# Sample values in fp32 column tiles, and all three products of the first token tiles from the first input part

**Trace summary.** How to read it: one execution, slowest core, us unless ns; L and a number is a source line. 1 busy time by engine, 2 the same in 40 slices (tenths; PEclk the granted TensorE clock), 3 DMA queues, 4 the chain that set the end, 5 groups by cost and what they waited for, 6 DMA issues and landing times.

```text
span 268.6 us, 4719 instructions; the slowest of 8 cores (266.4 to 268.6 us)
## 1 busy us (share of the span) xinstructions
PE 256.0 (95%) x2034; PEld 241.9 (90%) x2034; DVE 83.5 (31%) x183; ACT 66.0 (25%) x127; POOL 27.4 (10%) x42
## 2 busy tenths in 40 slices
PE   6799999999999999999999999999999999999980
PEld 6577779999989888998999999999999999998970
DVE  0699417215534335018114111110000000206156
ACT  3795117013314335323113111110000000003150
POOL 2245000000920000020700000000000000000003
PEclk9799999999999999999999999999999999999996
DMA  6998469996634629999999999999999993000002
GB/s 125 329 301 248 151 189 278 331 321 163 184 116 153 192 86 268 314 315 344 334 331 336 309 309 337 321 340 324 350 315 303 342 331 138 0 2 0 2 0 81
DMA packets 21812, 61.87 MB, mean 230 GB/s; under 512 B 4064, under 2 KB 6496, under 8 KB 21536
## 3 DMA queue, kind: packets, MB, share of 16 engines
q1 hardware_dynamic: 21504, 61.34, 71.7%
q10 hardware_dynamic: 288, 0.23, 0.2%
HBM read 60.30 MB, written 1.26 MB: 229 GB/s over the span
## 4 chain that ended last, share of the span: by engine, by line
PE 92%; DVE 3%; DMA 2%; ACT 1%; issue 0%; SPq 0%; DVEq 0%; ACTq 0%
PE ps L606 33%; PE ps L733 21%; PE ps L489 6%; PE ps L413 4%; PE ps L454 4%; PE ps L415 4%; PE ps L414 4%; PE ps L451 4%; PE ps L460 3%; DMA x_raw<-x_t 2%; PE ps L518 2%; PE ps L548 2%; PE ps L533 1%; DVE rs L1056 1%; PE ps L671 1%; DVE yg L910 1%
## 5 line engine op out<-in xcount | busy, mean ns | idle before, releaser
L606 PE MATMUL ps<-xg,w_raw 128*128 128x132 f32 x512 | 58.0, 277 | 0.4 <-DVE xg L913 0.4
L606 PEld LDWEIGHTS ps<-xg,w_raw 128*128 128x128 f32 x512 | 57.8, 190 | 0.6 <-DVE xg L913 0.6
L733 PE MATMUL ps<-hid,w_raw 128*128 128x132 f32 x512 | 57.8, 276 | 0.0
L733 PEld LDWEIGHTS ps<-hid,w_raw 128*128 128x128 f32 x512 | 57.7, 190 | 0.0
L413 PE MATMUL ps<-xs,w_part 128*128 128x336 f32 x64 | 21.1, 330 | 0.0
L415 PE MATMUL ps<-xs,w_part 128*128 128x336 f32 x64 | 20.3, 317 | 0.0
L414 PE MATMUL ps<-xs,w_part 128*128 128x336 f32 x64 | 20.3, 317 | 0.0
L1117 POOL TENSOR_TENSOR yg<-yg,rs 128x528 f32<-128x528 f32 (+1 forms) x3 | 3.8, 1268 | 142.0 <-DVE rs L1056 128.6
L860 ACT ACTIVATE sq<-ps 128x396 f32<-128x396 f32 (+1 forms) x8 | 3.1, 390 | 61.3 <-PE ps L733 55.4
L1090 DVE SCALAR_TENSOR_TENSOR hr<-ps,rf 128x264 f32<-128x264 f32 x16 | 6.7, 432 | 35.5 <-PE ps L606 35.3
L489 PE MATMUL ps<-xg_own,w_raw 128*128 128x132 f32 (+1 forms) x128 | 16.3, 290 | 0.0
(11 more groups left out here) (120 smaller groups left out, 286.4 us busy)
## 6 DMA issues: line engine op xcount, KB each, us to landing
w_raw<-w_stream SPq DMA_DIRECT2D x97, 512.0 KB, 15.1
bias<-bias_p SPq DMA_DIRECT2D x8, 320.0 KB, 3.1
x_raw<-x_t SPq DMA_DIRECT2D x7, 346.0 KB, 10.7
kc<-cache_k SPq DMA_DIRECT2D x1, 1024.0 KB, 9.2
vc<-cache_v SPq DMA_DIRECT2D x1, 1024.0 KB, 12.3
xa<-x_t SPq DMA_DIRECT2D x1, 528.0 KB, 15.2
w_raw<-w_stream SPq DMA_DIRECT2D x2, 256.0 KB, 5.4
inv<-inv_n SPq DMA_DIRECT2D x1, 296.0 KB, 13.0
```

What stands on the lines that cost most here:

```text
L606: mm = pe.matmul(out, w[:, k, :], right(k), start=(first and k == ks[0]), stop=(last and k == ks[-1]), skip_group_check=shared)
L733: mm = pe.matmul(out_at(1, m), w[:, k, :], hid[:, f, :], start=(f == 0), stop=(f == FT - 1))
```

**Timings so far.**

| what | value |
|---|---|
| median of 3 runs | 271.52 us (270.34 to 272.06) |
| the profiled execution, device time | 270.44 us |
| its longest span (core 7) | 268.6 us |
| what lies around the span | 1.8 us |
| spans of the 8 cores | 266.4 to 268.6 us |
| PE busy, of the span | 95% |
| DVE, ACT, POOL busy | 31%, 25%, 10% |

**Task.**

```python
h = rmsnorm(x, g_mix_pre)
qkvu = jnp.einsum("btd,de->bte", h, w_in)
v = qkvu[..., 2 * D_ATTN:3 * D_ATTN].reshape(B, T, N_HEADS, HEAD_DIM)
...
vb = jnp.concatenate([cache_v.astype(v.dtype), v], axis=1)[:, None]
...
pr = jax.nn.softmax(s, axis=-1).astype(vb.dtype)
return jnp.einsum("bnqhk,bnkhd->bnqhd", pr, vb)
```

**Change tried.** Four things are edited.

1. **Sample values.** DVE makes xg_s, the 32 sample columns of x times gain in fp32 (one operation of 32 columns per k, in place of the copy of 64). PE multiplies them by the unsplit weights w_raw in fp32, in four column tiles: tile j has the 32 tokens as stationary operand, streams weight columns 128j to 128j+127, and writes PSUM partitions 32j to 32j+31. That is one call of `sample_values(k)` (4 fp32 matmuls) per k, in place of 2 fp32r matmuls. Calls 0 to 6 stand behind the high-by-high products, call 7 at the end. One ACT operation then scales all (vs, now 128 partitions by 128).
2. **First part.** For k = 0 all three products of token tiles 0 and 1 come from the first input part (a semaphore x_first_low is new); DVE does the low part of x in two pieces, and the low weights between them. The low weights have a place of their own (wv_part), as w_raw must stay whole. On ACT, k = 1 does its x ahead of its weights.
3. **Sample attention.** The last transpose becomes four fp32 matmuls of 32 by 32 on diagonal tiles, since vs lies on four partition quarters; the last weighing reads each quarter. pts is copied in one operation.
4. **Store.** vs_new is written by four DMAs on SP in place of one.

```diff
+            def sample_values(k):
+
+                pe.wait_ge(sample_gained, k + 1)
+                for j in range(PAIRS):
+                    dims = slice(D_ATTN * (k % 2) + P * j, D_ATTN * (k % 2) + P * (j + 1))
+                    mm = pe.matmul(ps[quarter_rows(j), KEY_TILES, 0:P], xg_s[:, k, :], w_raw[slot_of(W_V + k // 2)][:, dims], start=(k == 0), stop=(k == KT - 1))
+                return mm
...
                 if k == 0:
+                    t0 = FIRST_TILES
                     pe.wait_ge(x_first, 1)
-                for t in range(KEY_TILES):
-                    if t == (FIRST_TILES if k == 0 else 0):
-                        pe.wait_ge(x_high, k + 1)
+                    for t in range(t0):
+                        pe.matmul(ps[:, t, :], xs[:, k, 0, token_tile(t)], w_hi, start=True, stop=False)
+                    pe.wait_ge(x_first_low, 1)
+                    for t in range(t0):
+                        pe.matmul(ps[:, t, :], xs[:, k, 1, token_tile(t)], w_hi, start=False, stop=False)
+                    pe.wait_ge(wv_low, 1)
+                    for t in range(t0):
+                        pe.matmul(ps[:, t, :], xs[:, k, 0, token_tile(t)], w_lo, start=False, stop=False)
+                pe.wait_ge(x_high, k + 1)
+                for t in range(t0, KEY_TILES):
                     pe.matmul(ps[:, t, :], xs[:, k, 0, token_tile(t)], w_hi, start=first, stop=False)
+
+                if not last:
+                    sample_values(k)
                 pe.wait_ge(x_low, k + 1)
-                for t in range(KEY_TILES):
+                for t in range(t0, KEY_TILES):
                     pe.matmul(ps[:, t, :], xs[:, k, 1, token_tile(t)], w_hi, start=False, stop=False)
-
-                pe.wait_ge(xs_put, k + 1)
-                pe.matmul(ps[0:2 * DEC, KEY_TILES, :], xs_s[:, k, :], w_hi, start=first, stop=False)
...
-                mm = pe.matmul(ps[0:2 * DEC, KEY_TILES, :], xs_s[:, k, :], w_lo, start=False, stop=last)
+                if last:
+                    mm = sample_values(k)
...
-                pe.transpose(turned(CACHE, KEYS)[0:DEC, :], prob_s[:, CACHE:SKEYS], ident[:, :]).then_inc(ts_mm, 1)
+                for j in range(PAIRS):
+                    mine = quarter_rows(j)
+                    mm = pe.matmul(turned(CACHE, SKEYS)[mine, :], prob_s[mine, CACHE:SKEYS], ident[mine, mine], start=True, stop=True)
+                mm.then_inc(ts_mm, 1)
...
-            copy(vs_low[0:DEC, :], ps[DEC:2 * DEC, KEY_TILES, :]).then_inc(vs_turned, 1)
+            times(vs[:, :], ps[:, KEY_TILES, 0:P], rt[:, KEY_TILES:KEY_TILES + 1]).then_inc(vs_put, 1)
...
-            sp.dma_start(vs_new, vs[0:DEC, :]).then_inc(v_out, 16)
+            for j in range(PAIRS):
+                sp.dma_start(vs_new[:, P * j:P * (j + 1)], vs[quarter_rows(j), :]).then_inc(v_out, 16)
```

More of the change, by code:

```diff
@@ L168, in build @@
     v_all = late("v_all", [KEY_TILES, D_ATTN])
-    vs = late("vs", [D_ATTN])
-    vs_low = late("vs_low", [D_ATTN])
+    vs = late("vs", [P])
     bias = [late(f"bias{s}", [KEYS]) for s in range(2)]
@@ L173, in build @@
     xg_own = at("xg_own", [KT, U_COLS], ("late", o))
+    wv_part = at("wv_part", [KT, D_ATTN], ("late", o + 4 * KT * U_COLS), F32R)
     pt = late("pt", [KEY_TILES, 2, P])
@@ L181, in build @@
     mix = at("mix", [KT, OWN], ("own", 0))
-    xs_s = at("xs_s", [KT, 2 * DEC], ("sample", 0), F32R)
+    xg_s = at("xg_s", [KT, DEC], ("sample", 0))
     prob_s = at("prob_s", [SKEYS], ("sample", 0))
-    pts = at("pts", [S_TILES, P], ("sample", 4 * SKEYS))
+    pts = at("pts", [SKEYS], ("sample", 4 * SKEYS))
     weighed_s = at("weighed_s", [P], ("sample", 0))
@@ L575, in sample_weigh @@
                 for i in range(S_TILES):
-                    n = P if i < S_TILES - 1 else DEC
                     for j in range(PAIRS):
-                        dims = slice(P * j, P * (j + 1))
-                        v = vc[:, i, dims] if i < S_TILES - 1 else vs[0:DEC, dims]
-                        mm = pe.matmul(ps[quarter_rows(j), 5, 0:P], pts[0:n, i, quarter_rows(j)], v, start=(i == 0), stop=(i == S_TILES - 1))
+                        mine = quarter_rows(j)
+                        if i < S_TILES - 1:
+                            turn, v = pts[:, P * i + DEC * j:P * i + DEC * (j + 1)], vc[:, i, P * j:P * (j + 1)]
+                        else:
+                            turn, v = pts[mine, CACHE:SKEYS], vs[mine, :]
+                        mm = pe.matmul(ps[mine, 5, 0:P], turn, v, start=(i == 0), stop=(i == S_TILES - 1))
                 mm.then_inc(pvs_mm, 1)
@@ L941, in _ @@
             dve.wait_ge(const_made, 5)
-            for t in range(KEY_TILES + 1):
-                n, lo = (P, C_KEYS + P * t) if t < KEY_TILES else (DEC, C_SAMPLE)
-                dve.tensor_tensor_reduce(out=diagonal[0:n, t, 0:n], in0=rb[0:n, lo:lo + n], in1=ident[0:n, 0:n], scale=1.0, scalar=0.0,
-                                         op0=ALU.mult, op1=ALU.add, accum_out=rt[0:n, t:t + 1]).then_inc(in_diag, 1)
+            for t in range(KEY_TILES):
+                lo = C_KEYS + P * t
+                dve.tensor_tensor_reduce(out=diagonal[:, t, :], in0=rb[:, lo:lo + P], in1=ident[:, :], scale=1.0, scalar=0.0,
+                                         op0=ALU.mult, op1=ALU.add, accum_out=rt[:, t:t + 1]).then_inc(in_diag, 1)
+            dve.tensor_tensor_reduce(out=diagonal[:, KEY_TILES, :].rearrange("p (j n) -> p j n", j=PAIRS),
+                                     in0=rb[:, C_SAMPLE:XC].unsqueeze(1).to_broadcast([P, PAIRS, DEC]),
+                                     in1=ident[:, :].rearrange("p (j n) -> p j n", j=PAIRS), scale=1.0, scalar=0.0,
+                                     op0=ALU.mult, op1=ALU.add, accum_out=rt[:, KEY_TILES:KEY_TILES + 1]).then_inc(in_diag, 1)
             dve.wait_ge(in_diag, KEY_TILES + 1)
-            dve.reciprocal(rt[:, 0:KEY_TILES], rt[:, 0:KEY_TILES]).then_inc(in_inv, 1)
-            dve.reciprocal(rt[0:DEC, KEY_TILES:KEY_TILES + 1], rt[0:DEC, KEY_TILES:KEY_TILES + 1]).then_inc(in_inv, 1)
+            dve.reciprocal(rt[:, :], rt[:, :]).then_inc(in_inv, 1)
             dve.reciprocal(rb[:, :], rb[:, :]).then_inc(in_inv, 1)
-            dve.wait_ge(in_inv, 3)
-            def sample_values():
-                dve.wait_ge(vs_turned, 1)
-                add(vs_low[0:DEC, :], vs_low[0:DEC, :], ps[0:DEC, KEY_TILES, :]).then_inc(vs_sum, 1)
-                dve.wait_ge(vs_sum, 1)
-                dve.tensor_scalar(vs[0:DEC, :], vs_low[0:DEC, :], rt[0:DEC, KEY_TILES:KEY_TILES + 1], 1.0, ALU.mult, ALU.mult).then_inc(vs_put, 1)
+            dve.wait_ge(in_inv, 2)
             def keys_put(j, c):
```

59 lines of the change are left out of this document (36 added, 23 removed).

**Effect.** About level: a run takes 0.43% less time than it did.

| | before | after |
|---|---|---|
| median, all runs on the same chips | 271.1 us (269.98 to 272.4, 22 runs) | 269.93 us (269.18 to 273.76, 22 runs) |
| the profiled execution's longest span | 268.6 us (core 7) | 268.0 us (core 2) |
| its shortest | 266.4 us | 266.8 us |

The ratio is 0.9957, with a 95% interval of 0.9946 to 0.9969: 1.2 us faster, less than half a percent, and clear of noise with this many runs. The forecast was 0.7 us faster.

The account below looks back on a forecast made before the run. PE's instruction stream was taken as the bound. Core 6, the slowest: 11.05 + 29.68 + 226.7 + 0.4, plus 0.1, gives 267.9 against 268.6, -0.7 us; median 270.8, range 269.1 to 272.4 us (8 in 10).

Parts of the forecast that it names:

- three sums: When k = 1 starts, what the stretch from there to the keys costs, and what is added to the block behind.
- The block behind: Everything from the keys' first matmul to the end: rigid 226.6 to 226.7 us, plus 0.4 for the small transposes.
- The stretch: From k = 1's first matmul to the keys' first: 29.68 us, 0.96 longer, with seven sample calls at 0.60.
- the lower sum of the rows: One sample call's cost from trace rows: 0.226 array time plus steps of 0.10, 0.11 and 0.10, together 0.54 us.
- the open load: Upper bound of a sample call: its first load, at most 0.11 us, is not hidden.
- the upper bound of 0.71: Sample call's highest cost, us: first load in the open and a wait for the whole matmul ahead (0.16).
- The start of k = 1: End of k = 0: core 7 at 10.96, 2.3 us earlier; core 6 at 11.05, 0.9 earlier, becoming the last.
- my signs of a wrong forecast: Call under 0.35 or over 0.8; PE waiting for DVE's low parts, xg_s in the value stage, or pair 1's keys.
- the first rival: PE's clock still falls, core 7 at 8.28 or core 6 at 11.05: 271.9 to 272.3 us; 0.27 with late weights.
- The cheap and the dear call: Rivals: steps hidden, call 0.23, about 268.1 us, chance 0.09; or call 1.2 us, time 275.0, chance 0.07.
- The first part does nothing: Rival: DVE's low part or first weights late, start gives 0.9 or less: +0.5, 272.0 us; 0.27 with clock.

Follow-up runs that it names:

- the pairs: Changed kernel with two sample calls back to back at every odd k instead of one at every k: 269.48 us against 270.79 before, ratio 0.9961.
- the doubled calls: Changed kernel with every sample call's matmuls issued twice in a row: 271.88 us, span 270.1, in one execution.
- the sample calls alone: Changed kernel without its first part, sample calls in column tiles kept: 272.5 us against 270.79 before, ratio 1.0066.
- the filler: Kernel before plus four idle 512-column matmuls behind the two early ones, nothing moved: 270.07 us against 271.12, ratio 0.9977.
- the first part alone: Kernel before with only the change's first part, sample values left in two fp32r matmuls per k: ratio 0.994; on another chip 0.9935.
- the two halves alone: The sample calls alone (ratio 1.0066) and the first part alone (ratio 0.994), each against the kernel before.

**Why the prediction was right.**

**The forecast.** Faster by 0.7, measured 1.2 (0.8 to 1.5 by the interval), within 1%, and inside the range. The longest span of the profiled executions fell by 0.6, where the sum had 0.7. The forecast rested on three sums.

**The block behind: right.** 227.0 was foreseen, 226.9 to 227.2 measured. The transposes cost 0.2, not 0.4; the other 0.1 is the step behind the last call, which I had counted in the stretch.

**The stretch: right in mechanism, too high in size.** 29.68 foreseen, 29.3 to 29.4 measured, against 28.7 before. A call costs 0.54 to 0.59 where 0.60 was taken, near the lower sum of the rows (0.54); the open load and the full wait for the matmul ahead of it, which made the upper bound of 0.71, are not there. That each call pays for its steps in and out is shown by the pairs (0.77 for two) and by the doubled calls (0.21 for each more).

**The start of k = 1: right in direction, wrong in which core and why.** The prediction named core 6 at 11.05, bound by the second half of the first weights, and put core 7 at 10.96. PE's rows name ACT's split of the weights (L774) on six cores of eight, at 10.85 to 11.54. But only on cores 0, 1 and 5 does ACT in turn wait for the weights; they land at another time in each execution and on each core, and ACT starts on them up to 0.45 us later than the 10.41 that I took. On cores 4 and 7 ACT waits for x of k = 1, at 9.64 and 9.76 where I had 9.07, and splits the weights straight behind it; on core 3 its row does not tell. And the last core, 2, was late for another reason, below. I had also taken the six early matmuls to cost nothing; on five cores they wait for DVE's low parts and take some 0.3 us more than a stream, which core 7 hides in its wait for ACT. A wait for the low parts was one of my signs of a wrong forecast; it was seen, and small. The latest start gained 1.5, not 2.2. That the forecast of the span came out to 0.1 is therefore luck in part: the start gained 0.7 less than foreseen, the stretch lost 0.3 to 0.4 less and the block 0.1 less. (From 8.28 on the kernel before has 13 matmuls and two sample ones in k = 0, not 15 and two; no sum uses that.)

**The clock: the first rival was wrong for this kernel.** In its profile no core falls in the first part, where three did in before and three with the sample calls alone; the filler, which moves no work, took the falls away as well. It is so in the other runs too: by the mark of 0.988, 181 of 488 cores fell in 61 runs of the kernel before on the three chips of the experiments, none of 168 in the changed kernel's 21, and 3 of 160 with the first part alone. It is no guarantee: in the second run of the first part alone, core 3 got its first input at 7.97 only, after 2.77 us of idle ahead of the six, and fell (mean clock 0.985, span 269.0). That also is the likeliest reason why the median fell by more than the profiled executions did (1.2 against 0.6): in 37 of those 61 runs the slowest core is one whose clock fell. And it says what the change's gain consists of. The median of the longest spans is 269.0 to 269.3 us before; the filler alone brings it to 268.2, the whole change to 268.1, the first part alone to 267.0 and 267.2. By these spans the clock that holds is worth about as much as the whole change, and the work moved ahead about what the calls and transposes take back; by the ratios (0.9977 for the filler, with no gain inside its interval, 0.9957 for the change) it is about half. No run separates the two inside the changed kernel. The prediction had priced both through the start of k = 1 and did not tell them apart.

**The cheap and the dear call: both wrong.** The steps are real, and the tiles overlap. The rule of the Trainium skill, TensorEngine Tiling (Array Packing), Key Properties, that a change of tiling mode drains the engine, agrees with 0.11 to 0.13 us at each side of every call. The Trainium skill, TensorE: Matmul & The Clock Gate, Measured speedup vs the span model, gives a pack of tiles the time of one matmul and about 4 ns for each further tile. The trace agrees inside a call only: its matmuls last 0.285 us in the median (core 2) and stand side by side, but the neighbours pay for the visit, and that decided here. **The first part does nothing: wrong**; alone it gives 0.994, more than the whole change.

**What was left at nothing.** ACT's order at k = 1 stood in the prediction as one step of the sum for the start, without a price of its own. Put back, it costs 0.6 to 1.3 us, as much as half or the whole of the change's gain. DVE's new order makes PE's early loads wait, as told above, and no more; PE waited for neither the pts copy nor the stores.

**Open.** By their ratios the two halves alone gave +1.8 and -1.6 us, together -1.2. The halves help each other by more than 1 us, in part because in k = 0 at half clock the sample call is dearer too (0.59 from its start to the next product on core 7, against 0.36), but intervals of 0.5 to 0.7 us on each don't settle the rest.

**What to carry to other kernels.**

Price a narrow-tile matmul by its steps in and out, not by its array time: here 0.33 us a visit against 0.21 for four tiles of fp32 work, so put visits together, as far as no buffer is given back later for it. When the tail behind a stage is rigid, look at every core's entry into the stage: the slowest core's reason differs from the next one's, and the gain ends where the second reason takes over. A gap ahead of a stage is worth filling with its own work for two reasons, the work itself and the clock that it keeps up; here idle filler alone gained half or more of what the whole change did, as far as its runs can tell.

**What the runs showed of the hardware.**

The granted clock of a window can say 1.00 where PE runs at half rate. On core 2 of the changed kernel:

```profile
5.82 1.19 PE L460 MATMUL ps<-w_part,xs 128*128 128x512 f32 x2 [0.61 <-ACT xs L777]
6.81 1.05 PE L463 MATMUL ps<-w_part,xs 128*128 128x512 f32 x2
7.66 1.05 PE L466 MATMUL ps<-wv_part,xs 128*128 128x512 f32 x2
8.51 1.48 PE L469 MATMUL ps<-w_part,xs 128*128 128x512 f32 x3
...
7.00:8.00 1.00, 1.00 (x4) 0.80 (x3) 0.68 (x2) 0.18 (x1) 0.10 (x1) 1.00 0.89 185
8.00:9.00 1.00, 1.00 (x4) 0.72 (x3) 0.24 (x1) 0.78 (x1) 0.45 (x1) 1.00 0.78 195
```

Four matmuls stand between 6.81 and 8.51, so the starts lie 0.43 apart, which is 512 columns at 1.2 GHz (0.2315 is the full-speed distance); on core 7 of the same execution they lie 0.27 to 0.30 apart, with waits for DVE among them. Yet the windows say 1.00. The warm-up matmuls show the same: their 18 instructions last 3.8 to 4.2 us from the first start to the last end on the cores of the two profiles, on six of the changed kernel's 4.21, which is 0.22 apart, where 128 columns of fp32 cost 0.113 later:

```profile
0.99 4.21 PE L440 MATMUL ps<-ones 128*128 128x128 f32 x18 [0.99 <-POOL ones L1155]
```

The first record of a change seems to come with the first fall, and what lies ahead of it is shown as full speed; I take that from these rows alone. The distance of matmul starts is the safer measure at a program's start. The Trainium skill, TensorE: Matmul & The Clock Gate, What's actually happening, has the clock start throttled and be released by activity; the warm-up's distances agree. It means that a core can be late because its clock was slow to rise, which the mean clock of its span (0.990) doesn't tell, and which the prediction had not thought of.
